# Even mixer of a two-layer decoder: places of six weight pieces' low parts in VectorE's order

**Profiler page.** The page is one execution under the profiler, slowest core; times in us unless marked ns, Lnnn a source line. Parts: engine busy times, 40 slices in busy tenths (PEclk is TensorE's granted clock), DMA queues, the critical chain, the costliest instruction groups (busy, mean ns, idle before and its releaser), DMA issues.

```text
span 1618.3 us, 25927 instructions
## 1 busy us (share of the span) xinstructions
PE 1564.6 (97%) x10470; PEld 1369.8 (85%) x10470; DVE 1288.7 (80%) x1405; ACT 1064.2 (66%) x1230; POOL 23.6 (1%) x32
## 2 busy tenths in 40 slices
PE   5989999999999999999999999999999999999997
PEld 4869999999899898888888888888888888888886
DVE  5975755555785466999998999998999998999996
ACT  3635544444743236777878787788787788787786
POOL 0000000000003000000000000000000000000000
PEclk8999999999999998999999999999999999999999
DMA  6423554554533109999999999999999999999980
GB/s 213 157 105 106 207 198 169 207 170 169 201 106 106 54 2 343 394 395 392 394 393 354 360 371 370 362 359 346 361 360 380 360 362 349 357 369 373 349 300 28
DMA packets 193079, 443.07 MB, mean 274 GB/s; under 512 B 10416, under 2 KB 11712, under 8 KB 192960
## 3 DMA queue, kind: packets, MB, share of 16 engines
q1 hardware_dynamic: 192960, 441.40, 75.1%
HBM read 440.32 MB, written 1.05 MB: 273 GB/s over the span
## 4 chain that ended last, share of the span: by engine, by line
PE 61%; DVE 0%; ACT 0%; issue 0%; DVEq 0%
PE ps L2235 19%; PE ps L2237 19%; PE ps L2236 19%; PE ps L2451 2%; PE ps L2405 1%; PE ps L2499 1%; PE ps L2131 0%; PE ps L2126 0%; PE ps L2148 0%; PE ps L2414 0%; PE ps L2539 0%; ACT moe_tok_hi L2263 0%; PE ps L2461 0%; DVE ps L2170 0%; DVE res L2528 0%
## 5 line engine op out<-in xcount | busy, mean ns | idle before, releaser
L2229 DVE TENSOR_TENSOR moe_w_lo<-ring_more,moe_w_hi 128x1024 fp32r<-128x1024 f32 x336 | 402.1, 1223 | 42.6 <-ACT moe_w_hi L2223 39.2
L2223 ACT CAST moe_w_hi<-ring_more 128x1024 fp32r<-128x1024 f32 x336 | 348.5, 1051 | 68.0 <-PE ps L2237 67.0
L2229 DVE TENSOR_TENSOR moe_w_lo<-ring,moe_w_hi 128x1024 fp32r<-128x1024 f32 x288 | 346.9, 1223 | 40.0 <-ACT moe_w_hi L2223 36.0
L2235 PE MATMUL ps<-moe_w_hi,moe_tok_hi 128*128 128x512 f32 x896 | 354.4, 396 | 0.7 <-ACT moe_tok_lo L2263 0.7
L2237 PE MATMUL ps<-moe_w_lo,moe_tok_hi 128*128 128x512 f32 x896 | 349.5, 390 | 0.0
L2236 PE MATMUL ps<-moe_w_hi,moe_tok_lo 128*128 128x512 f32 x896 | 348.7, 389 | 0.0
L2223 ACT CAST moe_w_hi<-ring 128x1024 fp32r<-128x1024 f32 x288 | 299.9, 1051 | 63.8 <-PE ps L2237 63.4
L371 DVE TENSOR_TENSOR d_w_lo<-ring,d_w_hi 128x1024 fp32r<-128x1024 f32 (+1 forms) x160 | 192.7, 1211 | 113.4 <-ACT d_w_hi L366 112.8
L366 ACT CAST d_w_hi<-ring 128x1024 fp32r<-128x1024 f32 (+1 forms) x160 | 165.0, 1036 | 177.5 <-PE ps L424 174.0
L422 PE MATMUL ps<-d_h_hi,d_w_hi 128*128 128x256 f32 x912 | 262.4, 288 | 11.8 <-DVE d_w_lo L371 6.8
L423 PE MATMUL ps<-d_h_lo,d_w_hi 128*128 128x256 f32 x912 | 258.6, 284 | 0.0
(11 more groups left out here) (382 smaller groups left out, 1713.2 us busy)
## 6 DMA issues: line engine op xcount, KB each, us to landing
ring<-in_o_moe_w_gate_dram SPq DMA_DIRECT2D x64, 1024.0 KB, 7.1
ring_more<-in_o_moe_w_down_dram SPq DMA_DIRECT2D x64, 1024.0 KB, 6.6
ring_more<-in_o_moe_w_up_dram SPq DMA_DIRECT2D x56, 1024.0 KB, 6.7
ring<-in_o_moe_w_up_dram SPq DMA_DIRECT2D x48, 1024.0 KB, 7.2
ring_more<-in_o_moe_w_gate_dram SPq DMA_DIRECT2D x48, 1024.0 KB, 7.0
ring<-in_o_moe_w_down_dram SPq DMA_DIRECT2D x32, 1024.0 KB, 5.9
res<-in_o_moe_w_down_dram SPq DMA_DIRECT2D x16, 1024.0 KB, 6.6
ring<-in_e_w_in_dram SPq DMA_DIRECT2D x7, 2048.0 KB, 8.5
```

What stands on the lines that cost most here:

```text
L2223: act.copy(x.w_hi[:, j % X_SPLIT, :], expert_slot(k, j // 2)[:, j % 2 * PIECE:(j % 2 + 1) * PIECE]).then_inc(x.hi_ready, 1)
L2229: dve.tensor_tensor(x.w_lo[:, j % X_SPLIT, :], expert_slot(k, j // 2)[:, j % 2 * PIECE:(j % 2 + 1) * PIECE], x.w_hi[:, j % X_SPLIT, :].bit ...
L2235: pe.matmul(out, x_hi, hi, start=start, stop=False)
```

**Timings so far.**

| | before |
|---|---|
| median of three executions (lowest to highest) | 1622.78 us (1621.4 to 1625.13) |
| the profiled execution: its own time, its span | 1620.36 us, 1618.3 us |
| granted clock of TensorE, mean | 0.986 |
| TensorE matmul, weight load busy | 1564.6 us (97%), 1369.8 us (85%) |
| VectorE busy | 1288.7 us (80%) |
| ScalarE busy | 1064.2 us (66%) |
| GpSimd busy | 23.6 us (1%) |

**Task.**

```python
def even_mixer(h, w_in, ml_conv_w, ml_conv_b, ml_gate_b, ml_norm_g, gla_gate_up, gla_gate_b, gla_norm_g, w_out):
    p = h @ w_in
    ml_qk, ml_v, ml_o, ml_if, g_q, g_k, g_v, g_r, g_low = split_cols(p, E_SPLITS)
    ml_qk = jax.nn.silu(causal_depthwise_conv(ml_qk, ml_conv_w, ml_conv_b))     # 4 taps
    ...
    h_ml = mlstm_chunkwise(heads(q_ml, 4), heads(k_ml, 4), heads(ml_v, 4), gates[..., :4], gates[..., 4:])
    h_ml = jax.nn.sigmoid(heads(ml_o, 4)) * h_ml
    h_ml = head_layer_norm(h_ml, EPS).reshape(bsz, t, ML_W) * ml_norm_g
    log_a = jax.nn.log_sigmoid(g_low @ gla_gate_up + gla_gate_b) / 16
    o_gla = gla_chunkwise(heads(g_q, 4) * 64 ** -0.5, heads(g_k, 4), heads(g_v, 4), log_a)
    o_gla = head_rms_norm(o_gla, EPS) * gla_norm_g * jax.nn.silu(g_r)
    return jnp.concatenate([h_ml, o_gla], axis=-1) @ w_out
```

**Change tried.** The four taps of a chunk of q or k are cut in two calls of two channel tiles each, and six low parts stand elsewhere in VectorE's list. Counted by pieces: 11 comes in the middle of `taps(1)` instead of behind it; 12 behind `taps(1)` instead of behind `crosses(1)`; 13 behind `crosses(1)` instead of behind `crosses(3)`; 14 stays behind `crosses(3)`. Piece 20 comes behind the last level and ahead of the weighted scores instead of behind them; 21 behind the weighted scores instead of behind the mLSTM values; 22 behind those values instead of behind their statistics; 23 and 24 behind the statistics, where 22 and 23 stood; 25 to 27 stay behind the normalised rows. No operation is added or taken away.

```diff
@@ -800,8 +800,8 @@
                 dve.tensor_tensor(half(c, 0), half(c, 0), half(gqk[:, 2:4, :], 0), ALU.mult)
                 dve.tensor_tensor(half(c, 1), half(c, 1), half(gqk[:, 0:2, :], 1), ALU.mult).then_inc(s.cross_ready, 1)
 
-            def taps(n):
-                for i in range(4):
+            def taps(n, first):
+                for i in (first, first + 1):
                     ch = (n - 1) * 4 + i
                     dve.wait_ge(s.tap_done, ch + 2 - i % 2)
                     for d in (1, 2, 3):
@@ -809,7 +809,8 @@
                                                        in1=qk[:, ch, d:], op0=ALU.mult, op1=ALU.add)
                         if d < 3 or i < 3:
                             step(ins)
-                ins.then_inc(s.conv_done, 1)
+                if first:
+                    ins.then_inc(s.conv_done, 1)
 
             kept = [0]
 
@@ -896,7 +897,9 @@
                 dve.scalar_tensor_tensor(out=wts[:, h, T:T + P], in0=b[:, P:T], scalar=cols[:, 0, 1, h:h + 1], in1=k.c("future")[:, 0:P],
                                          op0=ALU.subtract, op1=ALU.max).then_inc(s.limited, 1)
             lo()
-            taps(1)
+            taps(1, 0)
+            lo()
+            taps(1, 2)
             lo()
             dve.wait_ge(s.gqk_kept, 2)
             crosses(0)
@@ -904,8 +907,9 @@
             lo()
             crosses(2)
             crosses(3)
-            lo(2)
-            taps(2)
+            lo(1)
+            taps(2, 0)
+            taps(2, 2)
             lo()
             for i in (4, 5, 6, 7):
                 crosses(i)
@@ -950,7 +955,7 @@
                 for a in range(TH):
                     dve.tensor_scalar(xr[:, a, h, :], xr[:, a, h, :], mean_var[:, a, h, 0:1], rstd[:, a, h:h + 1], ALU.subtract,
                                       ALU.mult).then_inc(s.x_normal, 1)
-            lo(4)
+            lo(3)
             dve.wait_ge(s.gla_rooted, 1)
             for h in range(4):
                 for a in range(TH):
```

**Outcome.** New time over old: 0.996, so close to no change.

| | before | after |
|---|---|---|
| median (lowest to highest) of four executions each | 1623.61 us (1621.4 to 1625.13) | 1615.6 us (1614.44 to 1616.9) |
| the profiled execution: its own time, its span | 1620.36 us, 1618.3 us | 1614.44 us, 1612.4 us |
| granted clock, mean | 0.986 | 0.989 |
| TensorE matmul busy | 1564.6 us | 1561.2 us |
| VectorE busy | 1288.7 us | 1288.4 us |

The ratio is 0.996 with a 95% interval of 0.9946 to 0.9974: faster by 6.5 us of 1623.6 (4.2 to 8.8). The medians differ by 8.0 us, the spans of the two profiled executions by 5.9 us. Lines behind the taps are numbered one to five higher than before.

A forecast was written before the change was run, and what follows sets the result against it. In the even mixer TensorE and VectorE were taken to limit in turn. Sum: 2.25 us at the taps given back, 5.0 us kept behind the last level, 4.7 us counted, giving 1618.1 us, range 1615.3 to 1621.5.

The forecast's parts named there:

- The moves at the taps give nothing that lasts: Even mixer, pieces 11 to 16: the 2.25 us wait goes but returns at pieces 15 and 16; piece 16 starts as before.
- Piece 20's low part fits into VectorE's wait for the scores and brings everything behind it 1.95 us forward: Behind the last level: it fits into VectorE's 1.79 us wait; piece 20 and the weighted values come 1.95 us earlier.
- Piece 21 starts at about 110 us instead of 116.42, three short waits of 1.3 to 1.6 us each follow, and the clock stays up: Behind the weighted values: three TensorE waits for VectorE replace one of 4.42 us, so the clock should stay up.
- The normalised rows are ready earlier and set the turning, at about 122.5 us: Turning of the mLSTM rows: rows about 1.3 us earlier, turning at about 122.5 us instead of 127.53.
- From the turning on TensorE is busy without a gap and keeps the 5.0 us to the end: Behind the turning of the mLSTM rows: no TensorE gap, 5.0 us kept, of which 4.7 us counted.
- The strongest way to no gain: Three shorter waits lower the clock, pieces 22 to 24 at half speed: about 1 us left, 1622 us; no separate chance given.

The follow-up runs named there:

- run 46: Not a run's number: the unchanged kernel before was run 46 times beside the experiments, 1618.38 to 1624.09 us, median 1621.78 us.
- the second comparison: The whole change run again, unchanged, beside sixteen runs of the kernel before on the same chip: 1615.73 us against 1621.47, ratio 0.9962.

**Why the prediction was right, and where its sum was short.**

The main cause of the gain: two low parts of weight pieces reach TensorE earlier behind the last level of the even mixer. With the low part of piece 20 split while VectorE waited for the scores, a wait of 1.95 us goes; with that of piece 21 split ahead of the attention, a wait of 4.42 us goes, and with it the half clock behind it. From the start of piece 16 to the turning of the mLSTM rows the kernel takes 35.89 us instead of 41.11, 5.22 us less, and with these moves alone, the taps left as they were, it is 35.88 us and the time falls by 5.2 us (3.2 to 7.1). Piece 20 alone gave 2.27 us of the stretch, pieces 21 to 24 alone 3.08 us.

- *The moves at the taps give nothing that lasts.* Right. TensorE's waits there were 2.25 and 0.58 us and are 0.60, 1.27 and 0.86 us, 2.83 against 2.73 us. VectorE's timeline shows no idle time there from 58 to 89 us, so a low part that comes earlier pushes nothing but the tap operations behind it. With these moves alone the ratio was 0.9997 (0.9988 to 1.0006). The forecast named only pieces 15 and 16 for the returning wait; 0.60 us of it stood ahead of piece 12.
- *Piece 20's low part fits into VectorE's wait for the scores and brings everything behind it 1.95 us forward.* Right. Alone it brought piece 21 forward by 2.10 us and shortened the stretch to the turning by 2.27 us; the time fell by 3.6 us (2.3 to 5.0), more than this explains. The Trainium skill, Perfetto Trace Analysis (section Tensor Engine Instruction), says that VectorE's execution queue is a strict FIFO. This trace agrees: in the kernel after, the normalisation of the mLSTM rows at 120.50 us stands behind the low part of piece 24, which had waited 0.43 us for ScalarE. So it is the place in the list that counts.
- *Piece 21 starts at about 110 us instead of 116.42, three short waits of 1.3 to 1.6 us each follow, and the clock stays up.* The start (110.03 us), the number of waits and the clock (1.00 granted from 104 to 130 us) are right. The sizes are not: 1.68, 1.27 and 0.70 us, each outside the estimate, together 3.65 us where it gave 3.9 to 4.8.
- *The normalised rows are ready earlier and set the turning, at about 122.5 us.* Right: 122.69 us, with TensorE waiting for them. The rows' normalisation starts 1.6 us earlier, counted from piece 16 (33.70 us behind it instead of 35.29), where about 1.3 was counted; ScalarE's high part of piece 24 cost 0.43 us of it where 0.6 was counted.
- *From the turning on TensorE is busy without a gap and keeps the 5.0 us to the end: 4.7 us faster, 1618.1 us.* The 5.0 us are near what was measured at the turning, 5.22 us. That TensorE has no gap from there on is wrong: in every trace it stands idle for 1.27 us some 29 us behind the turning, and for 1.77 us, waiting for a low part, another 28 us on, at 184.72 us before and at 179.95 after. The waits are as long before as after and so take nothing from the lead. But behind the second one the granted clock fell to the lower level in five of the eight traces, all three with both late moves among them, and cost 1.5 us there. The lead is therefore not simply kept. It came out at 8.0 us between the first medians (6.5 by the ratio, 4.2 to 8.8), and at 5.7 us between those of 6 executions and 16, where the ratio gives 6.2 us (4.2 to 8.1). The forecast gain of 4.7 us lies in that interval, with some luck: what the clock does behind the turning was no part of its sum. The measured 1615.6 us lies 2.5 us under the forecast.
- *The strongest way to no gain, a clock that falls over the three short waits,* did not happen in any of the four executions whose trace has them (the whole change twice, the late moves alone, pieces 21 to 24 alone).

The second of the waits behind the turning, before and then after:

```profile
184.72 0.39 PE L422 MATMUL ps<-d_h_hi,d_w_hi 128*128 128x256 f32 x1 [1.77 <-DVE d_w_lo L371]
```

```profile
179.95 0.39 PE L422 MATMUL ps<-d_h_hi,d_w_hi 128*128 128x256 f32 x1 [1.77 <-DVE d_w_lo L371]
```

What the clock was worth stands apart. Before, pieces 21 to 23 took 11.11 us to the turning, part of it at 1.2 GHz. With the old order and the 4.42 us wait filled by idle matmuls the clock stayed at 1.00, and the turning came 1.16 us earlier; in the time no gain is clear of noise (ratio 0.9999, 0.999 to 1.0007). The other 4.06 us of the 5.22 come from the order (39.95 - 35.89 us, both at full clock). In the execution with only the moves at the taps, so with the old order of pieces 20 to 24, the clock was low for a shorter time (0.52 and 0.63 in the two stretches from 116 to 120 us), and the three pieces took 9.89 us, the same as the 9.87 us at full clock. So the low clock cost from nothing to 1.2 us, by execution, and the change is worth 4.1 to 5.2 us at its own place.

Where the rest of the 8.0 us comes from is only partly settled. Behind the even mixer no instruction differs, yet the lead changes on the way to the end, with stretches at a lower clock that an execution has or has not. Busy time of the two profiled executions in 20 us stretches, the granted clock third from the right, first before, then after:

```profile
180.00:200.00 20.00, 18.23 (x152) 18.03 (x151) 13.01 (x11) 11.93 (x13) 0.00 (x0) 1.00 0.53 196
460.00:480.00 20.00, 17.56 (x352) 16.89 (x351) 17.79 (x26) 5.47 (x9) 0.00 (x0) 0.91 0.31 106
580.00:600.00 20.00, 18.07 (x158) 17.94 (x152) 16.31 (x23) 8.60 (x13) 0.00 (x0) 0.91 0.01 2
```

```profile
180.00:200.00 20.00, 20.00 (x154) 20.00 (x155) 12.98 (x11) 9.27 (x9) 0.00 (x0) 0.91 0.31 107
460.00:480.00 20.00, 17.56 (x376) 16.82 (x376) 18.60 (x25) 7.48 (x12) 0.00 (x0) 1.00 0.29 104
580.00:600.00 20.00, 19.95 (x167) 19.77 (x167) 13.97 (x17) 6.46 (x8) 0.00 (x0) 1.00 0.01 1
```

By the times at which the same weight loads are issued, the kernel after loses 1.5 us of its lead around 180 us (two loads lie 15.44 us apart instead of 13.96), has 1.5 us back behind 480 us and 1.2 us more at 610 us. The last two are luck of that one execution: the low clock near 470 and 590 us stands in the other seven traces, the second one of the kernel after too. At the load issued near 610 us the two traces of the kernel after lead the trace of before by 6.05 us (609.89 - 603.84) and 3.62 us (609.89 - 606.27). The kernel before, run 46 times beside the experiments, took 1618.38 to 1624.09 us, a scatter of 5.7 us, as large as the change's own effect. Its first four runs have a median 1.8 us over that of the later 46 (1623.61 and 1621.78 us). So 4.1 to 5.2 us are shown at the place of the change, and about 2 us of the 8.0 are the sample of the kernel before. Whether the microsecond or two between the place and the 6.2 us of the second comparison are a lasting gain, or the low-clock stretches that those executions happened to have, stays open.

**What to carry to other kernels.**

Moving work to an earlier place in an engine's list pays where that engine is idle, not where it is full: among operations that follow each other without a gap the consumer's wait only moves, here 2.83 us into 2.73. Look for idle time of the producing engine ahead of a consumer's wait and put the producer's next step there; 1.2 us of work in a 1.8 us gap brought a wait of 1.95 us to nothing. Price the low clock behind a long wait only after asking what the faster engine will wait for next: filling the wait gave 1.16 us, not the 2.5 us that the slow matmuls had seemed to cost. Where single executions differ by as much as the change is worth, take a distance between two points of the trace beside the time, in more than one trace.

**What the hardware showed that was not expected.**

The same wait does not cost the same: behind 4.42 us without a matmul pieces 21 to 23 took 11.11, 10.94 and 9.89 us to the turning in three executions of kernels with the same order there, with the clock at 0.50 for different lengths. The Trainium skill, TensorE: Matmul & The Clock Gate (Part 1), says that the number of slow matmuls at the start of one and the same kernel differs from run to run, with the phase of the activity monitor. That the slow stretch varies these three show; that the phase is the reason no run here shows.

A short wait can bring the clock down, or not. Three waits of about 1.7, 1.25 and 0.7 us close together left it at 1.00 in each of four traces; in the kernel after TensorE was busy for 5.05 of the 8 us from 112 to 120 (1.01, 1.31, 1.71 and 1.02 us in the four stretches of 2 us). The single wait of 1.77 us near 180 us, between stretches in which TensorE was busy throughout, stands in all eight traces: in five of them the clock fell behind it (0.86, 0.50 and 0.78 in the three stretches of 2 us from 180 us in the kernel after), in three it stayed at 1.00.
